# Gates and branch projections with stationary weights over 512 tokens, and a group's weights behind the first step of a top-k quarter

**Profile.** One profiled execution on the slowest core, in us unless ns is written; L12 is line 12 of the kernel. 1 busy time (PEld: TensorE's weight loads), 2 busy tenths in 40 slices (PEclk: granted clock), 3 DMA queues, 4 the chain that ended last, 5 costly groups with the idle time before them and its releaser, 6 DMA issues.

```text
span 2268.1 us, 23904 instructions
## 1 busy us (share of the span) xinstructions
PE 1982.6 (87%) x8169; PEld 1227.1 (54%) x8169; DVE 1368.8 (60%) x3081; ACT 601.7 (27%) x1439; POOL 832.8 (37%) x586
## 2 busy tenths in 40 slices
PE   5999989999989899989988988887878887887777
PEld 3888878888879898544433333333333333333332
DVE  4422135455548442776877777767767767777766
ACT  4211123333333311332212122222121222221233
POOL 0422223113113231344544434434434444444452
PEclk8999999999989999999999998999999999998999
DMA  7111121221212123699999999999999999999997
GB/s 306 56 56 56 47 93 66 84 104 71 75 56 75 56 97 129 245 412 382 397 421 422 421 421 421 421 410 419 421 407 403 420 412 421 419 408 411 418 422 309
DMA packets 87892, 628.85 MB, mean 277 GB/s; under 512 B 9872, under 2 KB 11760, under 8 KB 13680
## 3 DMA queue, kind: packets, MB, share of 16 engines
q0 software_dynamic: 73728, 536.90, 57.4%
q1 hardware_dynamic: 14064, 90.71, 10.5%
HBM read 625.48 MB, written 2.10 MB: 277 GB/s over the span
## 4 chain that ended last, share of the span: by engine, by line
PE 50%; DMA 32%; DVE 12%; ACT 2%; issue 2%; DVEq 1%; SPq 0%; POOL 0%; ACTq 0%; POOLq 0%
PE ps L807 12%; DMA work<-in_peer_uv,wring 12%; DMA region_ab<-in_peer_uv,wring 9%; PE ps L439 8%; PE ps L441 8%; PE ps L440 8%; DMA wring<-in_peer_uv,wring 6%; PE ps L432 5%; DMA region_u<-in_peer_uv,wring 3%; PE ps L751 2%; PE ps L587 2%; DVE work L1571 1%; DVE region_ab L1571 1%; PE ps L783 1%; DMA region_u<-in_w_mod 1%
## 5 line engine op out<-in xcount | busy, mean ns | idle before, releaser
L1655 POOL DMA_INDIRECT work<-in_peer_uv,wring x188 | 221.7, 1179 | 326.3 <-PE ps L807 257.5
L1655 POOL DMA_INDIRECT region_ab<-in_peer_uv,wring x186 | 220.6, 1186 | 249.1 <-PE ps L807 231.6
L1571 DVE CUSTOM_DVE_ANT_0 work<-work,region_z 128x1024 f32<-128x1024 f32 x188 | 227.7, 1225 | 111.0 <-DMA work<-in_peer_uv,wring 104.2
L1571 DVE CUSTOM_DVE_ANT_0 region_ab<-region_ab,region_z 128x1024 f32<-128x1024 f32 x186 | 225.3, 1225 | 111.9 <-DMA region_ab<-in_peer_uv,wring 105.2
L807 PE MATMUL ps<-work,wring 128*128 128x512 f32 x380 | 195.2, 660 | 51.7 <-ACT wring L839 51.7
L839 ACT ACTIVATE wring<-wring 128x4 f32<-128x4 f32 (+3 forms) x163 | 33.8, 207 | 730.6 <-DVE wring L1571 730.3
L807 PE MATMUL ps<-region_ab,wring 128*128 128x512 f32 x364 | 185.8, 658 | 46.7 <-ACT wring L839 46.7
L807 PE MATMUL ps<-region_ab,tables 128*128 128x512 f32 x380 | 177.0, 607 | 21.1 <-ACT tables L839 21.1
L807 PE MATMUL ps<-work,tables 128*128 128x512 f32 x372 | 171.9, 603 | 25.8 <-ACT tables L839 25.7
L807 PEld LDWEIGHTS ps<-work,wring 128*128 128x128 f32 x380 | 77.9, 210 | 162.0 <-issue 123.4
L439 PE MATMUL ps<-w_slots,u_hi 128*128 128x256 f32 (+1 forms) x416 | 144.9, 348 | 17.1 <-DVE w_slots L1249 8.3
(11 more groups left out here) (255 smaller groups left out, 3976.4 us busy)
## 6 DMA issues: line engine op xcount, KB each, us to landing
region_z<-in_w_mod SPq DMA_DIRECT2D x16, 1024.0 KB, 4.9
wring<-in_w_ret SPq DMA_DIRECT2D x8, 1024.0 KB, 7.4
region_ab<-in_w_branch SPq DMA_DIRECT2D x8, 1024.0 KB, 4.8
wring<-in_w_q SPq DMA_DIRECT2D x8, 1024.0 KB, 9.3
region_z<-in_w_gate SPq DMA_DIRECT2D x7, 1024.0 KB, 4.8
wring<-in_w_diff SPq DMA_DIRECT2D x4, 1536.0 KB, 8.0
tables<-in_w_diff SPq DMA_DIRECT2D x4, 1536.0 KB, 7.9
wring<-in_w_mod SPq DMA_DIRECT2D x2, 2048.0 KB, 14.7
```

The costliest lines, as they stand in the source:

```text
L1571: dve.tensor_tensor_reduce(rows, rows, f_sb[:, t, :], 1.0, 0.0, ALU.mult, ALU.add, dots[:, b, e:e + 1]).then_inc(s("dots_done"), 1)
L1655: pool.indirect_dma_start(out=slot[i % NSLOTS], out_offset=None, in_=peer_uv[:, :], in_offset=bass.IndirectOffsetOnAxis(ap=idxs[:, n % NT, ...
```

**Old kernel.**

| | us |
|---|---|
| median of 3 executions | 2267.88 (2266.96 to 2268.37) |
| the profiled execution, its own time | 2269.87 |
| its span in the profile | 2268.1 |
| TensorE busy | 1982.6 (87%) |
| VectorE busy | 1368.8 (60%) |
| GpSimd busy | 832.8 (37%) |
| ScalarE busy | 601.7 (27%) |

**Computes.**

```python
p_ret  = (silu(g_pre) * groupnorm(yr) * ret_gn_g) @ w_br_ret          # 512 x 1024 @ 1024 x 1024
p_diff = (rms_per_head(o) * (1 - lam_init) * diff_gn_g) @ w_br_diff   # 512 x 1024 @ 1024 x 1024
mix = (sigmoid(gr) * p_ret + sigmoid(gd) * p_diff) @ w_out            # gr, gd: columns of u @ w_in
x = x + ga_a * rmsnorm(mix, post_mix_g)
f = modulate(rmsnorm(x, pre_ffn_g), sh_f, sc_f)

def peer_ffn(h, w_q, sub_keys, u_tab, v_tab):      # 8 heads, 16 experts of 16384 per head and token
    sc = einsum('thad,hakd->thak', (h @ w_q), sub_keys)
    s_top, i_top = top_k(sc, 16)                   # then the 16 best of the 16 x 16 sums
    g = softmax(s_fin)
    act = gelu(einsum('td,ted->te', h, u_tab[idx]))
    return einsum('te,ted->td', g * act, v_tab[idx])

x = x + ga_f * rmsnorm(peer_ffn(f, ...), post_ffn_g)
```

**Patch.** The weights become the stationary operand (128 columns of them) and all 512 tokens move: a gate or branch chunk of 128 columns is 8 slices x 3 = 24 matmuls. The result has the columns on the partitions, so the merged tiles need no transposes. The attention branch is now projected first, and its norm, its transposes and its split come first; the transposes stand in and behind four of the gate chunks, and the matmuls of the broadcast rows stand in the middle of the eight chunks of the second branch. The second half of the output weight is loaded in two parts. In units 5 and later the first step of a top-k quarter stands before the group's weights and the rest behind them.

```diff
+        def chunk_product(out_ap, c, hi, lo, src, first=0, end=KT, between=None):
+            cols = slice(c * P, (c + 1) * P)
+            for k in range(first, end):
+                pe.matmul(out_ap, hi[:, k, cols], src[0][:, k, 0:T], start=(k == 0), stop=False)
+                pe.matmul(out_ap, hi[:, k, cols], src[1][:, k, 0:T], start=False, stop=False)
+                last = pe.matmul(out_ap, lo[:, k, cols], src[0][:, k, 0:T], start=False, stop=(k == KT - 1))
+                if between is not None and k == KT // 2 - 1:
+                    between()
+            return last
...
-        gate_piece(1, 1, hi=gate1_hi)
-        with pe.Fori(1, 3) as i:
-            for b in range(2):
-                gate_piece(2 * i + b, b)
-        gate_piece(6, 0, row_half)
-        gate_piece(7, 1, turn_branch)
...
+        TURNS = {6: 0, 7: 2, 10: 4, 11: 6}
+        for g in range(2, 2 * KT):
+            n, c = g // 2, g % 2
+            if c == 0:
+                pe.wait_ge(s("gate_split"), n + 1)
+            pe.wait_ge(s("g_free"), max(4, g + 1))
+            turns = TURNS.get(g)
+            chunk_product(ps[:, g % 4, :], c, gate1_hi if n == 1 else slots[n % 2][2], slots[n % 2][1], (u_hi, u_lo),
+                          between=None if turns is None else lambda: turn_branch(turns)).then_inc(s("g_proj"), 1)
+            if turns is not None:
+                turn_branch(turns + 1)
+
+        for i in range(2 * KT):
+            n, c, of = i // 2, i % 2, i // KT
+            if c == 0:
+                pe.wait_ge(s("br_split"), n + 1)
+            if i % KT == 0:
+                pe.wait_ge(s("branch_split"), NT * (of + 1))
+            if i < 4:
+                pe.wait_ge(s("g_free"), 4 + 2 * KT - 3 + i)
+            else:
+                pe.wait_ge(s("br_free"), i - 3)
+            chunk_product(ps[:, i % 4, :], c, slots[n % 2][2], slots[n % 2][1], (branch_hi[of], branch_lo[of]),
+                          between=None if of == 0 else lambda: row_half(i - KT)).then_inc(s("br_proj"), 1)
...
-        for t in range(NT):
-            pe.wait_ge(s("m_ready"), 3 * NT + t + 1)
...
-                last = pe.transpose(ps[:, 2 * (t % 2) + k // 4, (k % 4) * P:(k % 4 + 1) * P],
-                                    gate[:, k // 4, t, (k % 4) * P:(k % 4 + 1) * P], ident)
-            last.then_inc(s("m_turned"), 1)
...
             for k in range(first, end):
+                if i == 0:
+                    pe.wait_ge(s("m_ready"), k + 1)
+                elif i == 1 and k == KT // 2:
+                    pe.wait_ge(s("out_w_1_end"), 16)
                 last = pe.matmul(ps[:, 4 + i % 2, :], mT[:, k, t * P:(t + 1) * P], WC[n][:, k, :],
...
+        for i in range(2 * KT):
+            of, j = i // KT, i % KT
+            if of == 1:
+                for k in range(4):
+                    n = 4 * j + k
+                    if n >= 4:
+                        dve.wait_ge(s("row_mm"), n - 3)
+                    ts(row_diag[:, k, :], ident, colv[:, n // 8, n % 8:n % 8 + 1], None, ALU.mult).then_inc(s("diag8"), 1)
+            dve.wait_ge(s("br_proj"), i + 1)
+            g = gate[:, (KT if of == 0 else 0) + j, :]
+            tt(g, ps[:, i % 4, :], g, ALU.mult).then_inc(s("br_free"), 1)
+            if of == 1:
+                dve.wait_ge(s("br_free"), i + 1)
+                tt(mT[:, j, :], g, gate[:, KT + j, :], ALU.add).then_inc(s("m_ready"), 1)
...
         def unit(n):
             for g, (first, end) in enumerate(GROUPS_OF[n]):
                 dot_products(n, g)
-                if n > NT and end % 4 == 0:
-                    for m, part in TOPKS[n][end // 4 - 1]:
-                        topk(m, part)
+                quarter = TOPKS[n][end // 4 - 1] if n > NT and end % 4 == 0 else ()
+                for m, part in quarter:
+                    topk_start(m, part)
                 weights(n, g)
+                for m, part in quarter:
+                    topk_rest(m, part)
```

More of the change, by code:

```diff
@@ L173, in build @@
     gate_raw = [ks(region_z[:, b * GW:(b + 1) * GW]) for b in range(2)]
-    branch_raw = [ks(region_y[:, b * GW:(b + 1) * GW]) for b in range(2)]
     TW = KT * T
-    branch_hi = [ks(half_of("z_hi", "region_u", 0, TW)[:, :]), ks(half_of("on_hi", "wring", 0, TW)[:, :])]
-    branch_lo = [ks(half_of("z_lo", "region_z", 0, TW)[:, :]), ks(half_of("on_lo", "region_ab", TW, TW)[:, :])]
+    branch_hi = [ks(half_of("on_hi", "region_o", 0, TW)[:, :]), ks(half_of("z_hi", "region_ab", 0, TW)[:, :])]
+    branch_lo = [ks(half_of("on_lo", "tables", 0, TW)[:, :]), ks(half_of("z_lo", "region_ab", TW, TW)[:, :])]
+    turned = [ks(tables[:, 0:TW]), ks(region_y[:, TW:2 * TW])]
     DW, DHALF = KT * 3 * P, KT // 2 * 3 * P
@@ L195, in build @@
     sg_sb = region_y[:, NT * D:].rearrange("p (t n) -> p t n", t=NT)
-    onT = region_y[:, NT * D:].rearrange("p (k t) -> p k t", k=KT)
     x_in = region_y[:, 0:NTA * D].rearrange("p (t n) -> p t n", t=NTA)
@@ L200, in build @@
     sigmoid = [region_o[:, b * D:(b + 1) * D] for b in range(2)]
-    zT = region_z[:, :].rearrange("p (k t) -> p k t", k=KT)
     f_sb = region_z[:, :].rearrange("p (t n) -> p t n", t=NT)
-    gate = work[:, :].rearrange("p (n t c) -> p n t c", n=4, t=NT)
+    gate = work[:, :].rearrange("p (g t) -> p g t", g=2 * KT)
     pair = 2 * D
@@ L403, in _ @@
             if n < 2:
-                sp.wait_ge(s("branch_turned"), NT)
+                sp.wait_ge(s("gate_split"), 7 + n)
             else:
                 sp.wait_ge(s("br_split"), n - 1)
-            load(branch_raw[n % 2], packed(w_branch, n), f"br_w_{n % 2}")
+            load(gate_raw[n % 2], packed(w_branch, n), f"br_w_{n % 2}")
+        sp.wait_ge(s("br_proj"), KT)
         load(x1, x_v, "ld_x2")
-        for b in range(2):
-            sp.wait_ge(s("br_proj"), 4 * (7 + b))
-            load(WC[b], packed(w_out, b), f"out_w_{b}")
+        sp.wait_ge(s("br_proj"), 14)
+        load(WC[0], packed(w_out, 0), "out_w_0")
+        sp.wait_ge(s("br_proj"), 16)
+        for k, name in ((0, "out_w_1"), (KT // 2, "out_w_1_end")):
+            load(WC[1][:, k:k + KT // 2, :], packed(w_out, 1)[:, k:k + KT // 2, :], name)
         load(wq_t, packed(w_q, 0), "ld_wq")
@@ L593, in first_scores, with gate_first @@
             scores(h, b, 0)
-        def gate_first(t):
+        def gate_first(c, half):
             pe.wait_ge(s("gate_split"), 1)
@@ L599, in gate_first @@
             pe.wait_ge(s("d_tfree"), 6 * DH + 2)
-            slot_product(ps[:, 6 + t // 2, (t % 2) * G1:(t % 2 + 1) * G1], t, 0).then_inc(s("g_proj"), 1)
+            last = chunk_product(ps[:, 6 + c, :], c, slots[0][2], slots[0][1], (u_hi, u_lo),
+                                 half * KT // 2, (half + 1) * KT // 2)
+            if half == 1:
+                last.then_inc(s("g_proj"), 1)
         def head(h, b, ahead):
@@ L612, in head @@
                 if not ahead:
-                    for u in ((0, 1), (2,), (3,), ())[t]:
-                        gate_first(u)
+                    for c, half in (((0, 0), (0, 1)), ((1, 0),), ((1, 1),), ())[t]:
+                        gate_first(c, half)
                 pe.wait_ge(s("d_comb"), NT * h + t + 1)
@@ L640, in _ @@
         head(DH - 1, 1, False)
-        def gate_piece(n, b, between=None, hi=None):
-            pe.wait_ge(s("gate_split"), n + 1)
-            for t in range(NT):
[L646 to L655, removed]
         def row_half(n):
@@ L666, in turn_branch @@
         def turn_branch(n):
-            t, src = n % NT, (y_sb if n < NT else o_sb)
+            t, src = n % NT, (o_sb if n < NT else y_sb)
             pe.wait_ge(s("branch_normed"), n + 1)
@@ L672, in turn_branch @@
             elif n == 1:
-                pe.wait_ge(s("row_copied"), 8)
+                pe.wait_ge(s("g_free"), 4 + 2)
             for k in range(KT):
@@ L698, in _ @@
-        for t in range(NT):
-            pe.wait_ge(s("m_ready"), 3 * NT + t + 1)
-            if t >= 2:
-                pe.wait_ge(s("m_copied"), t - 1)
-            for k in range(KT):
-                last = pe.transpose(ps[:, 2 * (t % 2) + k // 4, (k % 4) * P:(k % 4 + 1) * P],
-                                    gate[:, k // 4, t, (k % 4) * P:(k % 4 + 1) * P], ident)
-            last.then_inc(s("m_turned"), 1)
+        TURNS = {6: 0, 7: 2, 10: 4, 11: 6}
[9 more added lines that the diff above has]
+                turn_branch(turns + 1)
@@ L754, in mix @@
                 last.then_inc(s("mix"), 1)
-        pe.wait_ge(s("m_copied"), NT)
+        pe.wait_ge(s("branch_copied"), 2 * NT)
         mix(0)
         mix(1)
+        pe.wait_ge(s("row_copied"), 8)
         keys_of(0, 6)
@@ L1006, in _, with sigmoids @@
         act.sem_inc(s("g_free"), 4)
[L1007 to L1017, removed]
+        def sigmoids(n):
+            for g in (2 * n, 2 * n + 1):
+                act.wait_ge(s("g_proj"), g + 1)
+                do(gate[:, g, :], ps[:, 6 + g if g < 2 else g % 4, :], ACT.Sigmoid).then_inc(s("g_free"), 1)
         def row_half(n):
```

(201 more changed lines are left out.)

**Forecast.** TensorE was taken to bound the gates to the output projection, and DMA transfers the expert units. Gains of 15 + 3.3 + 3.4 + 3 + 5.5 = 30 us gave 2268 - 30 + 6 - 1 = 2243 us, range 2233 to 2257.

**Outcome.** The edit saved 1.1% of the run time.

The changed kernel takes 2242.82 us (median of 4 executions, 2239.69 to 2244.20) against 2267.42 us beside it: ratio 0.989, 95% interval 0.9873 to 0.9907, so 24.6 us less. The profiled execution has a span of 2240.5 us.

What follows compares the result with a forecast made beforehand.

Steps and rivals of the forecast that it cites:

- transposes of the merged tiles: Ahead of the output projection: removing the transposes and copies of the merged tiles (45 matmuls) saves some 5.5 us.
- The old waits: TensorE's idle 3.3 us before the broadcast rows, 3.4 us at the last branch transposes, about 3 us of low clock: removed.
- the width: Gates and branches: 768 matmuls of 512 columns replace 1536 of 256, gaining 9 to 18 us, taken as 15.
- the row steps: Second branch: each of eight chunks needs VectorE's diagonals in its middle, 0.7 us each, 6 us lost.
- TensorE sets the pace from the gates on: Gates to output projection: TensorE bounds the time, busy 87.00 of 87 us in the branches at full clock.
- The way to a slower time that the prediction named: Second branch: eight row steps each stall 3.3 us, 26 us waiting plus 10 to 15 us lost clock; 2275 us; slower 0.06.
- Time ahead of the first gather moves the end: Before the transfer-bound expert units: time won ahead of the first gather should move the end by as much.
- The weights within a unit: Expert units: weights that come earlier can win little, as transfers have no idle time left; put at 1 us.

**Why the prediction was right in its total and wrong in its terms.**

The forecast was 2243 us (2233 to 2257); the kernel takes 2242.8, 24.6 us less than before. The main cause is what stands around the matmuls, the waits that they meet and the transposes that they need, and not their width: with every matmul cut back to 256 tokens and all else as changed, the kernel still took 2247.6 us, 20 us less than before. The largest pieces, each priced by a run of its own, are a wait of TensorE on ScalarE at the start of the gates (taking that alone out of the kernel before gave 8.0 us) and the transposes of the merged tiles (putting those alone back cost 6.1 us). Against them stand new waits that cost 8.1 us. The old waits of 3.3 and 3.6 us, with the low clock behind them, have no run of their own; what the stages leave for them, an estimate that takes the pieces to add up, is 20.8 + 8.1 - 8.0 - 6.1 - 5 = 10 us, close to the 9.7 us forecast for them. The total came out by luck, because errors in the terms cancelled: the width gave 10 us less than forecast, a wait that was not forecast gave 8.0 us, new waits took 8.1 us, the row steps took nothing of their 6 us, and 4 us came behind the first gather, where none was forecast.

- **The width, put at 15 us: mis-sized, measured 5.** A matmul of 256 columns starts every 119.9 ns, one of 512 every 226.7 ns, so 768 x (2 x 119.9 - 226.7) ns = 10 us of TensorE time are saved, near the lower bound of the forecast's 9 to 18. Of these only the branches' 5 us reach the end (they took 94.4 us, and 99.3 us with the matmuls cut in two; the gates 95.5 and 95.3 us). The step that failed is that TensorE sets the pace from the gates on: it did in the branches, but in the gates what it saved it waited longer for VectorE. The Trainium skill, "TensorE: Matmul & The Clock Gate", section Back-to-back issue gap, gives an isolated warm matmul of N columns as N / 2.4 + 2.5 ns, 109 and 216 ns for 256 and 512 columns, and a stream of weight loads and matmuls at 512 columns as about 131 ns each. The trace agrees with neither: it has 119.9 and 226.7 ns, 13 ns above N / 2.4 at both widths.
- **The old waits, put at 3.3 + 3.4 us and 3 us of low clock: one was missed.** TensorE also stood 4.6 us at 691 us, behind sigmoids that ScalarE could not begin while it waited 8.25 us for VectorE's sums. With ScalarE's square roots, which do that waiting, moved behind those sigmoids the gates went from 110.5 to 104.1 us and the kernel to 2260.4. In the changed kernel ScalarE still waits 8.24 us there and TensorE does not. By the code, the results wait for the sigmoids in a ring of four PSUM banks (PSUM is where matmuls write); a chunk of 512 tokens fills a whole bank, so the ring holds two pieces of weight, where four half-filled banks held one. The changed kernel with its matmuls cut in two fills whole banks as well, and there the wait does not stand either.
- **The row steps in the second branch, put at 6 us of waiting for VectorE's diagonals: nothing.** The eight groups of row matmuls start 6.36 us apart, which is 24 x 0.2267 us of products and 0.9 us of their own, and TensorE is busy 52 of 52 us around them. VectorE's diagonals were ready each time.
- **New waits in the gates: not foreseen.** The transposes now stand between the gate chunks and wait 3.9 and 2.4 us for VectorE, a further 2.1 us go to GpSimd's split of a weight, and the clock granted over the two stretches of 10 and 14 us around the first two is 0.83 and 0.88. With the norm's subtraction and scaling left out the two waits vanished, the gates took 87.6 instead of 95.5 us and the kernel 2234.7. VectorE is late because the norm's operations stand ahead of what TensorE waits for, and by the trace because one of 1.23 us takes 5.50 us beside GpSimd's subtraction of a weight; no run prices that meeting alone. The Trainium skill, "GPSIMD Engine Reference", section 1. Specifications, says that GpSimd's interfaces to SBUF, the core's working memory, are shared with VectorE and contended by VectorE instructions with two SBUF inputs. The trace agrees, with 5.50 against 1.23 us for the same instruction. The way to a slower time that the prediction named, row steps that stall on VectorE with the clock low behind them, had the right kind of mechanism, a wait on VectorE, but at the wrong place.
- **The transposes of the merged tiles, put at 5.5 us: right, slightly small.** Putting them back made the stage 7.1 us longer in the trace and the kernel 6.1 us slower; the further 1.6 us are VectorE's last product and sum, which the first matmuls of the output projection now cover.
- **Time ahead of the first gather moves the end: right.** The stages from the gates to the output projection became 20.8 us shorter, and the end came 24.6 us earlier (21 to 29 by the interval: 2267.42 x 0.0093 and x 0.0127).
- **The weights within a unit, moved ahead of most of a top-k quarter and put at 1 us: nothing.** That move alone gave a ratio of 1.0005 (0.9996 to 1.0014), and with it undone the changed kernel took 2243.3 us. The transfers run at 0.99 to 1.00 of the expert units with either order.

Left open: from the first gather to the end the profiled execution took 1340.0 us before and 1335.4 us after (1336.0 with the weights' order undone, 1339.4 with it alone). In all eight profiled kernels it took 1338.9 to 1340.0 us with the old gates and branches and 1333.6 to 1336.0 us with the new ones, the one with 256-token matmuls among them. These 4 us come with the changed gates and branches, not with the weights' order and not with the width; no run tells what in the expert units makes them.

**What to carry to other kernels.**

A stage in which TensorE is nearly always busy can still be paced by another engine: faster matmuls there only lengthen its waits, so look for the engine that the waits name before a matmul is made cheaper. Operands turned so that a product comes out in the layout of the next step save the transposes and their exposed wait, and results that fill whole PSUM banks make the ring ahead of the reader deeper (two pieces of weight here instead of one). Before work is moved between other work, count the moved work's producer at its length beside its neighbours, not alone.

**What the runs showed of the hardware that was not expected.**

VectorE's operations on 128 x 1024 elements with both inputs in SBUF take 1.22 to 1.23 us alone and 5.5 us where they meet a GpSimd subtraction of 5.24 us. Its products with one input in PSUM did not slow down: in the changed kernel one of 128 x 512 elements took 0.69 us at 779.12 us, within a GpSimd subtraction that ran from 776.16 to 780.77 us, and 0.69 us at 784.57 us with none running. Even four VectorE operations on 128 x 128 elements, in the kernel before, took 4.50 us beside a GpSimd subtraction of 4.50 us that had begun 0.7 us earlier; that was the 3.3 us wait ahead of the row matmuls. Four of the same took 0.95 us at 766.55 us, with no subtraction beside them.

Behind TensorE's wait of 3.9 us the granted clock was down. The changed kernel's timeline there:

```profile
712.03 0.39 PE L458 MATMUL ps<-u_hi,w_slots 128*128 128x512 f32 x1
716.34 1.94 PE L676 MATMUL ps<-small_t,region_o 128*128 128x128 f32 x8 [3.92 <-DVE tables L1429]
717.93 0.78 PE L456 MATMUL ps<-u_hi,w_slots 128*128 128x512 f32 x1
718.50 0.63 PE L457 MATMUL ps<-u_lo,w_slots 128*128 128x512 f32 x1
```

The eight transposes take 1.94 us instead of 1.03 (at 750.83 us), close to twice as long, as at the 1.2 GHz level, and the matmuls are back at 0.39 us from 719.68 us on. With the waits of 3.9 and 2.4 us gone, 6.3 us, the gates became 7.9 us shorter. The length of a wait alone does not tell what the clock does: behind the 2.1 us wait that ended at 702.15 us 1.00 was granted (697 to 712 us), while in the kernel without the norm 0.82 was granted (703 to 712 us) behind the 1.9 us wait that was left.
